# Pacing the first DMAs of a hybrid decoder step: four transfers under way at the start

## The chip, the cores and the metric

The kernel is one launch on the eight cores of one Trainium2 chip. The metric is device time in microseconds (us) of the slowest core; a lower number is better. All work is in f32. The eight cores run the same program on different rows of the prompt and share nothing while they run.

## What is computed

One layer of a hybrid decoder, for 1024 prompt tokens and 8 sequences of 4 sampled tokens, model width 1024. A combined input projection feeds a sliding-window attention (group A) and a gated short convolution (group B); then come an output projection, an MLP of width 4096 with squared ReLU, and a gated per-layer embedding.

```python
def decoder_layer(x, p, ...):
    h = rmsnorm(x, g_mix_norm)
    z = h @ w_in
    q, k, v, b_gate, c_gate, hc = jnp.split(z, SPLITS, axis=-1)
    ...
    x = x + mixed @ w_o
    hm = rmsnorm(x, g_mlp_norm)
    x = x + jnp.square(jax.nn.relu(hm @ w_up)) @ w_down
    gate = jax.nn.sigmoid(rmsnorm(x, g_ple_norm) @ w_ple_gate)
    x = x + gate * (p @ w_ple)
```

Each core takes 128 prompt tokens, the 128 before them (for the attention window) and 4 sampled tokens: 260 columns. Every core needs every weight.

## The kernel before

Activations lie with features on the 128 partitions and tokens along the free axis, so a weight tile of 128x128 is the stationary operand and the tokens stream past it. The work of TensorE is a fixed list of units: first `k` and `v` for each of the eight feature tiles of x (they need all 260 columns), then `q`, the convolution's `c`, `h` and `b`, the embedding `p`, the output projection, `up`, `dn` and `gt`. PE runs the list in its order and waits on semaphores for what a unit needs.

All loads are issued by SyncE (SP) on one queue, in the order of the code:

- `x_first` (x row 0, with a table of gains in front; 282 KB) and seven `x_rest` transfers (x rows 1 to 7; 258 KB each). A "row" here is one feature tile of x with the two weight tiles for `k` and `v` that belong to it. Each has its own semaphore, `x_landed[k]`, which counts 16 when the transfer is complete. ACT squares the row, DVE multiplies it by the gain (the tile `h`), and PE does its four matmul passes for `k` and four for `v`.
- ten weight blocks of 512 KB, one transfer each (`w_alone`, blocks 0 to 9, semaphores `alone_landed[c]`). Block 0 is the first quarter of `q`, block 1 the second, and so on. Between them stand small tables (`const`, `attn`, `smp`).
- the rest of the weights in pairs of blocks of 1 MB (`in_w`), with two more small loads. The 12 pairs of the ring `weights` are filled without a wait; from there on each pair waits for `seg_done`, which says that PE has left the place.

```python
            sp.dma_start(x_row(0), ins["x_first"]).then_inc(x_landed[0], 16)
            for k in range(1, KT):
                sp.dma_start(x_row(k), ins["x_rest"][k - 1]).then_inc(x_landed[k], 16)
```

In the texts below x0 to x7 are the transfers of the x rows and c0 to c3 those of weight blocks 0 to 3.

Of the kernel before, what the change touches and what calls it, by code (L numbers as in the profile page):

```python
# [24 lines left out]
KT = D // P  # L25
# [89 lines left out]
WARM_UP = 10  # L115

ALONE = 10

BANKS = 3
B3, B4, B5, B6, B7 = 3, 4, 5, 6, 7  # L120
# [22 lines left out]
def layer(nc, ins, outs):  # L143
    ctx = ExitStack()
    with ctx:
# [97 lines left out]
        x_landed = [sem(f"x_landed{k}") for k in range(KT)]  # L243
# [3 lines left out]
        w_landed = [sem(f"w_landed{s}") for s in range(RING)]  # L247
        alone_landed = {c: sem(f"alone_landed{c}") for c in range(ALONE)}
        seg_done = sem("seg_done")
# [35 lines left out]
        def chunk(c):  # L285
            return weights[:, (c // 2) % RING, c % 2, :]

        def wait_landed(eng, c, t):
# [4 lines left out]
            elif t == 0:  # L293
                if c < ALONE:
                    eng.wait_ge(alone_landed[c], 16)
                else:
                    eng.wait_ge(w_landed[c // 2 % RING], 16 * (c // 2 // RING + (c // 2 % RING >= ALONE // 2)))

        def wait_taken(eng, kind, n):

            if kind in "kv":
                eng.wait_ge(kv_taken[kind], 1)
            else:
                eng.wait_ge(bank_free[UNIT[kind, n] % BANKS], UNIT[kind, n] // BANKS + 1)
# [22 lines left out]
        @block.sync  # L327
        def _(sp):


            def x_row(k):
                first, last = VEC_COLS + k * X_ROW if k else 0, VEC_COLS + k * X_ROW + T + KV_COLS
                return x_rows[:, first:last]

            sp.dma_start(x_row(0), ins["x_first"]).then_inc(x_landed[0], 16)  # L335
            for k in range(1, KT):
                sp.dma_start(x_row(k), ins["x_rest"][k - 1]).then_inc(x_landed[k], 16)  # L337
            small = {1: [(const_in[:, :], "const", const_landed)],
                     3: [(attn_in[:, :], "attn", attn_landed), (smp_in[:, :], "smp", attn_landed)],
                     5: [(w_p[:, 0:1024], "w_p", wp_landed[0])],  # L340
                     6: [(p[:, :], "p_t", p_landed), (w_p[:, 1024:2048], "w_p_rest", wp_landed[1])]}
            for pair in range(CHUNKS // 2):
                if pair >= RING:

                    sp.wait_ge(seg_done, CHUNK_DONE[2 * (pair - RING) + 1])
                if pair < ALONE // 2:
                    for c in (2 * pair, 2 * pair + 1):
                        sp.dma_start(chunk(c), ins["w_alone"][c]).then_inc(alone_landed[c], 16)  # L348
                else:
                    sp.dma_start(weights[:, pair % RING, :, :], ins["w"][pair - ALONE // 2]).then_inc(w_landed[pair % RING], 16)  # L350
                for dst, src, landed in small.get(pair, []):
                    sp.dma_start(dst, ins[src]).then_inc(landed, 16)

            sp.wait_ge(rope_done, 1)
            sp.dma_start(outs["k_t"], roped[:, MAIN]).then_inc(stored, 16)
            wait_taken(sp, "v", 0)
            sp.dma_start(outs["v_t"], v_z[:, MAIN]).then_inc(stored, 16)
            sp.wait_ge(u_made, 1 + 2 * CT)
            sp.dma_start(outs["u_t"], u[:, :, :]).then_inc(stored, 16)
            sp.dma_start(outs["k_old"], ins["k_old"]).then_inc(stored, 16)  # L360
            sp.dma_start(outs["v_old"], ins["v_old"]).then_inc(stored, 16)
            for n in range(KT):
                sp.wait_ge(y_made, n + 1)
                sp.dma_start(outs["y_t"][:, n, :], x2[:, n, :]).then_inc(stored, 16)
            sp.wait_ge(stored, 16 * (5 + KT))
# [580 lines left out]
def lay_out(inputs):  # L946
# [30 lines left out]
    w = np.concatenate(stream)  # L977
    alone, w = w[:ALONE], w[ALONE:]
    w = np.ascontiguousarray(w.reshape(-1, 2, P, CHUNK).transpose(0, 2, 1, 3))
# [60 lines left out]
```

## Time and profile before

| | us |
|---|---|
| median of 3 runs | 207.56 (207.29 to 207.78) |
| the profiled execution, its own time | 207.17 |
| its span on the slowest core (first to last instruction) | 205.4 |
| spans of the eight cores | 204.3 to 205.4 |
| TensorE busy (matmul row) | 199.8 |

The profiled execution's time lies 1.8 us over its span and 0.39 us under the median of the runs. Times in the rows below are counted from the start of the span of the core named; where none is named it is core 3, which shares the longest span with core 0. Matmul ends in the trace are modelled, so waits of PE are best read from the weight loads (PEld), which are the first thing that a unit does.

### The profile page before, as it was taken

The numbers are of one execution on the slowest core, as the hardware profiler recorded it, in microseconds if no ns is written. First come the engines' busy times: TensorE is split into PE (matmuls) and PEld (weight loads), VectorE is DVE, ScalarE is ACT, GpSimd is POOL, SyncE is SP. The second block draws the span as 40 slices with busy tenths as digits, with TensorE's granted clock in tenths as the row PEclk, the third lists the DMA queues.
The fourth block names the chain that finished last, engine by engine and source line by source line (L and its number), as shares of the span: only waits on it lengthen the run. The fifth ranks groups of instructions, "written<-read, shape, count | busy, mean of one in ns | idle before, by whom it ended". The sixth has DMA issues, their size and how long they took to land.

```text
span 205.4 us, 4097 instructions; the slowest of 8 cores (204.3 to 205.4 us)
## 1 busy us (share of the span) xinstructions
PE 199.8 (97%) x1697; PEld 195.3 (95%) x1697; DVE 78.4 (38%) x256; ACT 34.4 (17%) x94; POOL 29.0 (14%) x76
## 2 busy tenths in 40 slices
PE   7989999999999999999999999999999999999993
PEld 7868998999799999999999999999999999999993
DVE  1535774999465733322333332410110011011553
ACT  4311203983610410000000000000000000000421
POOL 3000152113434740000000000000110111011000
PEclk9999999999999999999999999999999999999999
DMA  6999999999999999999999999999999950000011
GB/s 158 259 276 344 326 336 340 320 357 333 337 332 327 341 340 345 325 351 327 354 340 346 341 337 332 332 349 324 319 345 337 337 211 3 0 0 3 13 54 40
DMA packets 11202, 55.41 MB, mean 270 GB/s; under 512 B 1280, under 2 KB 2832, under 8 KB 5680
## 3 DMA queue, kind: packets, MB, share of 16 engines
q1 hardware_dynamic: 11184, 55.15, 80.7%
q8 instruction: 13, 0.21, 0.4%
q14 instruction: 5, 0.04, 0.1%
HBM read 54.20 MB, written 1.08 MB: 269 GB/s over the span
## 4 chain that ended last, share of the span: by engine, by line
PE 89%; DMA 6%; SPq 2%; DVE 0%; issue 0%; ACT 0%
PE banks L515 85%; DMA weights<-in_w_alone 6%; SPq L337 1%; PE banks L415 1%; PE banks L442 1%; SPq L348 1%; PE banks L428 0%; PE banks L395 0%; PE banks L374 0%; PE banks L391 0%; PE banks L448 0%; SPq L335 0%; ACT sigm L618 0%; DVE sigm L915 0%; DVE t_scaled L906 0%
## 5 line engine op out<-in xcount | busy, mean ns | idle before, releaser
L515 PE MATMUL banks<-x1g,weights 128*128 128x132 f32 x512 | 58.0, 276 | 0.0
L515 PEld LDWEIGHTS banks<-x1g,weights 128*128 128x128 f32 x512 | 57.8, 190 | 0.0
L515 PE MATMUL banks<-sq,weights 128*128 128x132 f32 x512 | 57.8, 276 | 0.0
L515 PEld LDWEIGHTS banks<-sq,weights 128*128 128x128 f32 x512 | 57.7, 190 | 0.0
L515 PE MATMUL banks<-h,weights 128*128 128x132 f32 (+1 forms) x256 | 30.8, 279 | 1.2 <-DMA weights<-in_w_alone 1.2
L515 PEld LDWEIGHTS banks<-h,weights 128*128 128x128 f32 x256 | 29.8, 190 | 2.0 <-DMA weights<-in_w_alone 1.8
L896 DVE TENSOR_SCALAR relu<-banks 128x132 f32<-128x132 f32 x32 | 9.4, 295 | 37.7 <-PE banks L515 37.7
L612 ACT ACTIVATE x2g<-x,x_rows 128x132 f32<-128x132 f32 x8 | 3.2, 405 | 112.0 <-DVE x L902 112.0
L900 DVE TENSOR_TENSOR t_scaled<-banks,rvar 128x132 f32<-128x132 f32 x8 | 2.4, 295 | 51.4 <-PE banks L515 51.4
L515 PE MATMUL banks<-x2g,weights 128*128 128x132 f32 x128 | 14.7, 276 | 0.0
L515 PEld LDWEIGHTS banks<-x2g,weights 128*128 128x128 f32 x128 | 14.6, 190 | 0.0
L898 DVE TENSOR_TENSOR sq<-relu 128x132 f32<-128x132 f32 x32 | 9.4, 295 | 1.1
L691 POOL TENSOR_TENSOR norm_sum<-x 128x132 f32<-128x132 f32 x1 | 0.4, 405 | 63.0 <-DVE x L902 63.0
L694 POOL TENSOR_TENSOR norm_new<-x 128x132 f32<-128x132 f32 x7 | 2.8, 406 | 44.2 <-DVE x L902 44.2
L515 PE MATMUL banks<-h,x_rows 128*128 128x260 f32 x32 | 7.9, 410 | 0.0
L515 PEld LDWEIGHTS banks<-h,x_rows 128*128 128x128 f32 x32 | 6.5, 210 | 1.2 <-issue 0.2
L515 PE MATMUL banks<-mix_c,weights 128*128 128x132 f32 x64 | 7.5, 276 | 0.0
L515 PE MATMUL banks<-mix_a,weights 128*128 128x132 f32 x64 | 7.4, 276 | 0.0
L515 PEld LDWEIGHTS banks<-mix_c,weights 128*128 128x128 f32 x64 | 7.4, 190 | 0.0
L515 PEld LDWEIGHTS banks<-mix_a,weights 128*128 128x128 f32 x64 | 7.3, 190 | 0.0
L696 POOL TENSOR_TENSOR norm_sum<-norm_sum,norm_new 128x132 f32<-128x132 f32 x14 | 6.5, 463 | 1.1
L716 DVE TENSOR_SCALAR h<-x_rows 128x260 f32<-128x260 f32 x8 | 2.8, 355 | 7.7 <-DMA x_rows<-in_x_first 4.2
(160 smaller groups left out, 150.5 us busy)
## 6 DMA issues: line engine op xcount, KB each, us to landing
weights<-in_w SPq DMA_DIRECT2D x43, 1024.0 KB, 19.0
weights<-in_w_alone SPq DMA_DIRECT2D x10, 512.0 KB, 14.7
x_rows<-in_x_rest SPq DMA_DIRECT2D x7, 258.0 KB, 6.3
out_y_t<-x SPq DMA_DIRECT2D x8, 66.0 KB, 1.6
w_p<-in_w_p SPq DMA_DIRECT2D x1, 512.0 KB, 19.5
w_p<-in_w_p_rest SPq DMA_DIRECT2D x1, 512.0 KB, 18.4
x_rows<-in_x_first SPq DMA_DIRECT2D x1, 282.0 KB, 3.3
out_u_t<-u SPq DMA_DIRECT2D x1, 272.0 KB, 7.6
```

Of the source, the lines that this page charges most:

```text
L337: sp.dma_start(x_row(k), ins["x_rest"][k - 1]).then_inc(x_landed[k], 16)
L348: sp.dma_start(chunk(c), ins["w_alone"][c]).then_inc(alone_landed[c], 16)
L415: e = pe.matmul(banks[:, SCORE_BANKS[2 * i + g], e_ * 2 * WIN:(e_ + 1) * 2 * WIN], roped[rows, q0:q0 + OWN], roped[rows, 0:2 * WIN], start ...
L442: e = pe.matmul(banks[rows, B6, :], v_t[:, s, rows], p_t[:, g, s, :], start=(s == 0), stop=(s == 1))
L515: e = pe.matmul(bank, w, operand(kind, k), start=(i == 0 and first), stop=(last and part is None))
L612: act.activation(x2g[:, n, :], x2[:, n, :], ACT.Copy, scale=vec[:, V_PLE + n:V_PLE + n + 1])\
L694: pool.tensor_tensor(norm_new[:, n % 2, :], src[:, n, :], src[:, n, :], ALU.mult).then_inc(squared, 1)
L696: pool.tensor_tensor(norm_sum[:, :], norm_sum[:, :], norm_new[:, n % 2, :], ALU.add).then_inc(sums, 1)
L716: dve.tensor_scalar(h[:, k, :], x[:, k, :], vec[:, V_MIX + k:V_MIX + k + 1], None, ALU.mult).then_inc(h_made, 1)
L896: dve.tensor_scalar(relu[:, n % 2, :], out, 0.0, None, ALU.max).then_inc(free, 1)
L898: dve.tensor_tensor(sq[:, n, :], relu[:, n % 2, :], relu[:, n % 2, :], ALU.mult).then_inc(sq_made, 1)
L900: dve.tensor_tensor(t_scaled[:, n % 2, :], out, rvar1[:, :], ALU.mult).then_inc(free, 1)
```

## The change

Eight waits are added to SP's program and nothing else. A transfer of x rows 4 to 7 is issued only when the row four places ahead has landed (x4 waits for x0, x5 for x1, x6 for x2, x7 for x3). Weight blocks 0 to 3 follow the same pattern: c0 waits for x4, c1 for x5, c2 for x6, c3 for x7. Everything behind c3 is issued as before, without such a wait.

```diff
@@ -115,6 +115,7 @@
 ALONE = 10
+PACE = 4
 
@@ -334,6 +335,8 @@
             sp.dma_start(x_row(0), ins["x_first"]).then_inc(x_landed[0], 16)
             for k in range(1, KT):
+                if k >= PACE:
+                    sp.wait_ge(x_landed[k - PACE], 16)
                 sp.dma_start(x_row(k), ins["x_rest"][k - 1]).then_inc(x_landed[k], 16)
...
@@ -345,6 +348,8 @@
                 if pair < ALONE // 2:
                     for c in (2 * pair, 2 * pair + 1):
+                        if c < PACE:
+                            sp.wait_ge(x_landed[KT - PACE + c], 16)
                         sp.dma_start(chunk(c), ins["w_alone"][c]).then_inc(alone_landed[c], 16)
```

The start of SP's program before, with the waits that each issue carries (no row here carries one; `x7` at the end of a row is a count of seven issues):

```order
L335 DMA x_rows<-in_x_first 128x564
L337 DMA x_rows<-in_x_rest 128x516 x7
L348 DMA weights<-in_w_alone 128x1024 x4
L352 DMA const_in<-in_const 128x520
L348 DMA weights<-in_w_alone 128x1024 x4
```

The same place of SP's program in the changed kernel, whose lines stand one to five further down:

```order
L336 DMA x_rows<-in_x_first 128x564
L340 DMA x_rows<-in_x_rest 128x516 x3
L340 DMA x_rows<-in_x_rest 128x516 [waits x_landed0]
L340 DMA x_rows<-in_x_rest 128x516 [waits x_landed1]
L340 DMA x_rows<-in_x_rest 128x516 [waits x_landed2]
L340 DMA x_rows<-in_x_rest 128x516 [waits x_landed3]
L353 DMA weights<-in_w_alone 128x1024 [waits x_landed4]
L353 DMA weights<-in_w_alone 128x1024 [waits x_landed5]
L353 DMA weights<-in_w_alone 128x1024 [waits x_landed6]
L353 DMA weights<-in_w_alone 128x1024 [waits x_landed7]
L357 DMA const_in<-in_const 128x520
L353 DMA weights<-in_w_alone 128x1024 x4
```

The order of the issues is the same; eight of them now carry a wait for a landing, and all that stands behind them on SP is behind those waits too. The instructions of the other engines are the same as before, in the same order.

## Rows read from the trace of the kernel before

**Rows 1.** Spans of cores 0, 3 and 5, with the mean granted TensorE clock:
```profile
core 0: 205.4 us, clock 1.000
...
core 3: 205.4 us, clock 0.999
...
core 5: 204.3 us, clock 0.999
```

**Rows 2.** Chain that ended last, core 3: start us, us, what:
```profile
6.03 12.86 DMA weights<-in_w_alone
...
77.63 112.95 PE banks L515 x1004
```

**Rows 3.** Waits of PE and of its weight loads on transfers, core 3, whole span: total, times, longest:
```profile
PE banks L515 <- DMA weights<-in_w_alone: 1.2, 2, 0.8
PEld banks L515 <- DMA weights<-in_w_alone: 1.8, 2, 1.2
```

**Rows 4.** Timeline of PE's weight loads, core 3: start, length, what, idle before it:
```profile
11.40 1.61 PEld L515 LDWEIGHTS banks<-h,x_rows 128*128 128x128 f32 x8 [0.18 <-issue]
14.23 0.52 PEld L515 LDWEIGHTS banks<-h,weights 128*128 128x128 f32 x4 [1.22 <-DMA weights<-in_w_alone]
...
18.94 1.87 PEld L515 LDWEIGHTS banks<-h,weights 128*128 128x128 f32 x16 [0.59 <-DMA weights<-in_w_alone]
```

**Rows 5.** Timeline of SP, core 3: x1 to x7, c0 to c3, `const`:
```profile
1.26 3.25 SPq L337 DMA_DIRECT2D x_rows<-in_x_rest  x7
4.55 2.59 SPq L348 DMA_DIRECT2D weights<-in_w_alone  x4
7.18 0.68 SPq L352 DMA_DIRECT2D const_in<-in_const  x1
```

**Rows 6.** DMA issues one by one, core 3: x0 to x7, c0, c3, `const`; last, us to landing:
```profile
x_rows<-in_x_first SPq DMA_DIRECT2D x1, 282.0 KB, 3.3
x_rows<-in_x_rest SPq DMA_DIRECT2D x1, 258.0 KB, 3.2
x_rows<-in_x_rest SPq DMA_DIRECT2D x1, 258.0 KB, 5.2
x_rows<-in_x_rest SPq DMA_DIRECT2D x1, 258.0 KB, 5.3
x_rows<-in_x_rest SPq DMA_DIRECT2D x1, 258.0 KB, 6.3
x_rows<-in_x_rest SPq DMA_DIRECT2D x1, 258.0 KB, 6.4
x_rows<-in_x_rest SPq DMA_DIRECT2D x1, 258.0 KB, 7.3
x_rows<-in_x_rest SPq DMA_DIRECT2D x1, 258.0 KB, 7.5
weights<-in_w_alone SPq DMA_DIRECT2D x1, 512.0 KB, 9.6
weights<-in_w_alone SPq DMA_DIRECT2D x1, 512.0 KB, 13.5
const_in<-in_const SPq DMA_DIRECT2D x1, 260.0 KB, 13.6
```

**Rows 7.** Stretches of core 3: engines' busy us, then granted clock, DMA share, GB/s:
```profile
2.00:4.00 2.00, 2.00 (x11) 2.00 (x10) 0.00 (x0) 0.29 (x2) 0.56 (x3) 1.00 0.95 272
4.00:6.00 2.00, 2.00 (x10) 1.90 (x10) 0.67 (x2) 0.74 (x2) 0.00 (x0) 1.00 0.82 161
...
8.00:12.00 4.00, 4.00 (x20) 3.35 (x19) 2.58 (x9) 1.68 (x4) 0.00 (x0) 1.00 1.13 307
...
40.00:150.00 110.00, 110.00 (x970) 108.39 (x969) 45.04 (x152) 15.49 (x48) 17.16 (x41) 1.00 1.00 337
```

**Rows 8.** Core 0: timeline of DVE at x3 and x7:
```profile
8.63 0.36 DVE L716 TENSOR_SCALAR h<-x_rows 128x260 f32<-128x260 f32 x1 [1.23 <-DMA x_rows<-in_x_rest]
...
13.53 0.36 DVE L716 TENSOR_SCALAR h<-x_rows 128x260 f32<-128x260 f32 x1 [2.27 <-DMA x_rows<-in_x_rest]
```

**Rows 9.** Core 0: timeline of PE's weight loads for x7 and for c0:
```profile
14.00 0.74 PEld L515 LDWEIGHTS banks<-h,x_rows 128*128 128x128 f32 x4 [1.53 <-DMA x_rows<-in_x_rest]
14.79 0.60 PEld L515 LDWEIGHTS banks<-h,weights 128*128 128x128 f32 x4
```

## Prediction

> **What bounds the kernel now.** I read the spans of the cores first: cores 0 and 3 set the time with 205.4 us, and the quickest, core 5, needs 1.1 us less [rows 1]. The chain of waits of core 3 says what kind of program this is: a transfer of a weight block that ends at 6.03 + 12.86 = 18.89 us, and from there PE alone, of which one piece runs 112.95 us without a break [rows 2]. The list of waits confirms it: over the whole span PE's weight loads wait for a transfer twice, 1.8 us in all [rows 3], and the timeline puts both at the start, 1.22 us before block c0 at 14.23 and 0.59 before c2 at 18.94 [rows 4]. So this kernel is a start of some 14 to 19 us that transfers set, and then a PE that never waits for a transfer again, at a granted clock of 1.00 [rows 7] (2.4 GHz, the higher of its two levels). Whatever moves the first weights by 1 us moves the end by 1 us, unless it stays below those waits.
>
> Which transfer counts differs by core. On core 3 the last x row is worked off by 13.0 (11.40 + 1.61) and PE then waits for c0. On core 0 x7 came late: DVE takes it at 13.53 [rows 8], PE waits 1.53 us for it, and c0 is there when x7's work is done at 14.74, with no wait ahead of 14.79 [rows 9]. Two different waits lead to the same span, so both x7 and c0 have to be followed.
>
> **Landings before.** SP issues x0 at 0.81, x1 to x7 from 1.26 on, one every 3.25/7 = 0.46 us, c0 to c3 from 4.55 on and `const` at 7.18 [rows 5]. (x0's issue: 0.45 before x1's by the same pace.) With the times to landing [rows 6] this gives, on core 3: x0 4.1, x1 4.5, x2 6.9, x3 7.5, x4 9.0, x5 9.5, x6 10.9, x7 11.6, c0 14.2; c1 lies between c0 and c2, about 15.5; c2 18.9, c3 20.1 (issued at 6.6), `const` 20.8. They land in the order of issue. A transfer that finds little ahead of it needs 3.2 to 3.3 us (x0, x1), and the later ones take longer because they queue. x7's 7.5 us is thus mostly queue, and issuing it later costs nothing as long as the queue ahead of it is not empty when it gets there. That is the question on which the change turns.
>
> **The waits, one by one.** The new bound on each paced transfer is the landing of the one four places ahead plus the time that a transfer needs with little ahead of it. For an x row I take x0's 3.3 us. A weight block is 230 KB larger than x0, which at the 337 GB/s of the long stretch [rows 7] is 0.7 us more, so 4.0. Where the bound lies before the old landing, the queue still covers the wait, and the difference is the cover:
>
> x4: 4.1 + 3.3 = 7.4 against 9.0, cover 1.6. x5: 4.5 + 3.3 = 7.8 against 9.5, cover 1.7. x6: 6.9 + 3.3 = 10.2 against 10.9, cover 0.7. x7: 7.5 + 3.3 = 10.8 against 11.6, cover 0.8. c0: 9.0 + 4.0 = 13.0 against 14.2, cover 1.2. c1: 9.5 + 4.0 = 13.5 against about 15.5, cover 2.0. c2: 10.9 + 4.0 = 14.9 against 18.9, cover 4.0. c3: 11.6 + 4.0 = 15.6 against 20.1, cover 4.5.
>
> All eight are covered, the thinnest, x6 and x7, by 0.7 and 0.8 us. On core 0 x3 lands at 8.6 and x7 at 13.5 [rows 8]: 8.6 + 3.3 = 11.9, cover 1.6. The wait instructions themselves are eight more on SP, which does nothing else then; even at a tenth of an issue each (0.05 us) they stay inside these covers.
>
> **What is queued behind the waits.** SP is held in order, so `const` and blocks c4 on now go out after c3, which waits for x7: c3 at 11.65, `const` at about 11.65 + 2.59/4 = 12.3 instead of 7.18, 5.1 us later. It landed at 20.8; 12.3 + 3.3 = 15.6, cover 5.2. From there SP issues a block every 0.65 us (2.59 for four) while a block takes 512 KB / 337 GB/s = 1.5 us to move, so SP runs ahead again. On core 0 c3 goes out at 13.55 and is bound to 17.6. PE starts on c0 there at 14.79 and on core 3 needs 18.35 - 14.23 = 4.1 us from c0 to the point where it stands waiting for c2 (18.94 less 0.59); c2 and then c3 come after that, so c3 is not wanted before 18.9. Cover 1.3 or more. A row that lands late thus holds back SP, but nothing that PE wants soon.
>
> **Sum.** Removed: nothing. Added on the path: 0 us for the eight waits, 0 for `const` and the blocks behind, since each has a cover named above. On the profiled execution's own terms that is 207.17 + 0 = 207.2; that execution lay 0.39 under the median of the runs, so for a median I write 207.5. The unknown cost is the time of a refill in a loaded queue, and its two ends come from rows: 3.3 us (x0, nothing ahead) and 5.2 us (x2, third in line). I take the lower, since in the paced queue three other transfers are still moving while a new one starts up, and its start-up lies beside them.
>
> **The rivals.**
>
> *Slower: a refill takes longer than the queue covers.* The place is the first hand-over, x2 to x6 and x3 to x7, then x4 to c0. x2 took 5.2 us although only two rows lay ahead of it, and landed 2.4 us after x1. If a refill in the loaded stretch takes 5.2 us, x6 lands at 6.9 + 5.2 = 12.1 (1.2 later), x7 at 12.7 (1.1 later) and c0 at 9.0 + 5.2 + 0.7 = 14.9 (0.7 later); x7's work takes 11.6 to 13.0 = 1.4, done at 14.1, so c0 decides and core 3 ends 0.7 later: 207.5 + 0.7 = 208.2. It begins to show where a refill takes more than 4.0 us (x6) and costs at the end from 4.5 (c0). For it: x2 itself. Against it: x2's 5.2 contains the time of two rows ahead of it, so it isn't a start-up time alone. The Trainium skill speaks for this rival (DMA: Bandwidth & Descriptors, section Latency and other measured facts): an HBM access takes 0.2 us on average and 2 us at high load. By that a refill would take up to 3.3 + 1.8 = 5.1 us, an estimate, and the end would come at about 208.1. No row here shows a single access; x2's 5.2 us is what would fit it.
>
> *Faster: the deep queue itself is what slows the start.* From 4 to 6 us the DMA moves 161 GB/s, after 272 before and against 307 from 8 to 12 [rows 7]. In those two us SP issues x7 and the first blocks back to back [rows 5]; in the changed kernel SP is still from 2.6 to 4.1 and again from about 5.1 to 6.9. If issuing, or the number of waiting transfers, causes the dip, then at 272 GB/s those 2 us would move 222 KB more, worth 222/337 = 0.7 us. c0 would land at 13.5, PE's 1.22 us of waiting shrinks by 0.7, and x7 on core 0 comes earlier as well: 207.5 - 0.7 = 206.8. Against it: SP goes on issuing between 7.18 and 12 us, where the rate is 307.
>
> *The change doesn't hold anything that matters.* Since landings are in order, c0 to c3 do not overtake the x rows now, so there is little for the pacing to protect; this is the forecast itself, seen from the other side. Behind c3 all is issued unpaced, so the limit of four holds only up to about 11.6 us.
>
> **How the numbers follow.** No change within 0.2% (0.4 us, about what a measurement of this kernel can tell from no change): 0.50; its own range is 207.1 to 207.9. Slower by a refill of 4.5 to 5.2 us and more: 0.28, 207.9 to 208.4. Faster by a quicker start: 0.22, 206.6 to 207.1. I put slower ahead of faster because thin covers of 0.7 and 0.8 us are measured, while the cause of the dip is a guess. The range of 206.8 to 208.2 leaves out about the outer third of each of the two rivals. Predicted is 207.5.
>
> **What the profile after would show.** On SP, waits on x_landed before x4 to c3, x4 going out at about 4.1, x7 at 7.5, c0 at 9.0, c3 at 11.6. Times to landing of x4 to x7 fall from 6.3 to 7.5 us to between 4 and 5, that of c0 from 9.6 to about 5.2, with the landings themselves in place (x7 about 11.6, c0 about 14.2 on a core like core 3). PE's wait ahead of c0 stays near 1.2 us or goes over to x7. If x6 and x7 land a us later and DMA GB/s falls between 8 and 12 us, the slower rival is right; if GB/s between 4 and 6 rises well over 161 and c0 lands before 13.7 on most cores, the faster one is. The prediction is wrong too if a late block behind c3 makes PE wait after 19 us, where it now never waits.

## The result and the profile after

The changed kernel is slower: 210.16 us (median of six runs, 209.52 to 210.93) against 207.49 us before (six runs taken beside them, 207.29 to 208.17). The ratio is 1.0124, interval 1.0106 to 1.0142, so about 2.6 us. The forecast was 207.5 in a range of 206.8 to 208.2; it was wrong.

In many runs some cores were held at a granted clock near 0.87 whatever the kernel (times near 233 us), so the ratios leave those runs out, and beside them I give the median span over all cores whose mean clock was above 0.95, called *full-clock cores*. By that measure before is at 204.7 us (214 spans) and the changed kernel at 206.95 (48 spans), so an ordinary core loses 2.25 us, and the slowest of eight a little more.

Spans of three cores of the profiled execution after (its own time is 210.54 us), to hold beside [rows 1]:

```profile
core 0: 207.7 us, clock 1.000
core 1: 208.8 us, clock 0.989
...
core 3: 205.9 us, clock 1.000
```

Every core is longer than before; the mean span of the eight went from 204.8 to 206.8. The chain of waits that ends last, on core 1 (start us, us, what), answers to [rows 2]:

```profile
0.81 2.81 DMA x_rows<-in_x_first
3.63 6.08 DMA x_rows<-in_x_rest
9.73 7.06 DMA weights<-in_w_alone
...
81.02 112.95 PE banks L520 x1004
```

Before, one transfer of a weight block that was issued at 6.03 stood at the head of the chain. Now three transfers stand there end to end: x0, then x4, which had to wait for x0, then c0, which had to wait for x4. On this core the paced transfers have become the critical path, and c0 lands at 16.79. The piece of PE that runs without a break is 112.95 us as before.

The timeline of SP on core 3 (x1 to x7, c0 to c3, `const`) answers to [rows 5]:

```profile
1.26 7.27 SPq L340 DMA_DIRECT2D x_rows<-in_x_rest  x7
8.86 4.80 SPq L353 DMA_DIRECT2D weights<-in_w_alone  x4
13.70 0.43 SPq L357 DMA_DIRECT2D const_in<-in_const  x1
```

The DMA issues one by one on the same core (x4, x6, x7, c0, `const`; last, us to landing) answer to [rows 6]:

```profile
x_rows<-in_x_rest SPq DMA_DIRECT2D x1, 258.0 KB, 4.3
...
x_rows<-in_x_rest SPq DMA_DIRECT2D x1, 258.0 KB, 5.2
x_rows<-in_x_rest SPq DMA_DIRECT2D x1, 258.0 KB, 5.1
weights<-in_w_alone SPq DMA_DIRECT2D x1, 512.0 KB, 6.0
...
const_in<-in_const SPq DMA_DIRECT2D x1, 260.0 KB, 7.1
```

The times to landing did fall, x6 from 7.3 to 5.2 us and c0 from 9.6 to 6.0, but less than the issues moved back. Read issue by issue on all eight cores, the mean landings are:

| us | x4 | x5 | x6 | x7 | c0 | c1 | c2 | c3 |
|---|---|---|---|---|---|---|---|---|
| before | 9.2 | 9.9 | 10.7 | 12.0 | 14.0 | 15.4 | 17.4 | 18.8 |
| after | 9.2 | 10.2 | 11.7 | 13.2 | 15.6 | 17.1 | 19.2 | 20.8 |
| issue to landing after | 5.1 | 5.0 | 4.3 | 4.8 | 6.4 | 6.8 | 7.4 | 7.6 |

x4 is where it was, x6 and x7 are 1.0 and 1.1 us late, c0 1.6 and c3 2.0. The stretches of core 3 (engines' busy us, then granted clock, DMA share, GB/s) show when the time is lost, beside [rows 7]:

```profile
2.00:4.00 2.00, 2.00 (x12) 2.00 (x10) 0.00 (x0) 0.29 (x2) 0.55 (x3) 1.00 0.91 192
4.00:6.00 2.00, 2.00 (x12) 1.76 (x12) 0.71 (x2) 0.84 (x2) 0.00 (x0) 1.00 0.98 224
8.00:12.00 4.00, 3.58 (x16) 2.50 (x14) 2.01 (x6) 1.26 (x3) 0.00 (x0) 1.00 1.00 165
40.00:150.00 110.00, 110.00 (x969) 108.40 (x969) 45.56 (x153) 15.92 (x50) 17.25 (x41) 1.00 1.00 332
```

Between 8 and 12 us the rate is 165 GB/s instead of 307; over the eight cores the mean fell from 305 to 207. Those 4 us move about 400 KB less, which at the rate of the long stretch is 1.2 us. In the long stretch PE is busy throughout, as before.

What PE makes of it is best seen on core 1, in the timeline of the weight loads for x7 and for c0 (in brackets the idle time ahead), beside [rows 4] and [rows 9]:

```profile
15.41 0.74 PEld L520 LDWEIGHTS banks<-h,x_rows 128*128 128x128 f32 x4 [2.42 <-DMA x_rows<-in_x_rest]
16.83 0.94 PEld L520 LDWEIGHTS banks<-h,weights 128*128 128x128 f32 x4 [0.68 <-DMA weights<-in_w_alone]
```

PE stands 2.42 us for x7 and 0.68 more for c0. Over the eight cores PE's weight loads wait 3.4 us for transfers on the mean, against 1.7 before.

A third wait comes later, and it hangs on a transfer that carries no new wait but stands behind those that do: the small table `smp` (8.4 KB), which goes out behind block 7. POOL waits for it, and what POOL makes goes through DVE and ACT into a statistic (`stat_s`) that PE needs for the attention. On core 5 before, POOL's start and the weight load that uses the statistic:

```profile
26.68 0.19 POOL L662 COPY u<-attn_in 128x8 f32<-128x8 f32 x1 [2.89 <-DMA smp_in<-in_smp]
```
```profile
32.94 1.60 PEld L415 LDWEIGHTS banks<-roped 64*128 64x128 f32 x16
```

The same two after:

```profile
29.22 0.19 POOL L667 COPY u<-attn_in 128x8 f32<-128x8 f32 x1 [3.40 <-DMA smp_in<-in_smp]
```
```profile
35.44 1.60 PEld L420 LDWEIGHTS banks<-roped 64*128 64x128 f32 x16 [0.77 <-ACT stat_s L556]
```

`smp` lands at 28.9 on the mean of the cores instead of 26.9. On seven of the eight cores the statistic begins 5.9 to 6.0 us after POOL's start, and on six PE waits 0.1 to 0.8 us for it (before on two, 0.1 and 0.5). So it is not c0 alone that is late: the whole stream of transfers from c0 on lands 1.6 to 2.2 us later on the mean, and PE meets that at several places.

Back on core 1, which has no such third wait, two stretches show a smaller loss that follows the wait for x7 and c0:

```profile
12.00:16.00 4.00, 1.96 (x10) 1.40 (x9) 0.95 (x3) 0.42 (x1) 0.00 (x0) 1.00 0.97 271
16.00:20.00 4.00, 3.73 (x16) 3.13 (x15) 0.68 (x2) 0.48 (x1) 0.00 (x0) 0.57 0.97 279
```

After a stretch in which PE was busy for half of the time, the granted clock of the next is 0.57, which is mostly the lower of its two levels, 1.2 GHz, and PE does 16 matmuls there where the other cores do 29 to 38. Before, cores go from the landing of c0 to their end in 190.5 to 191.2 us; core 1 needs 208.8 - 16.8 = 192.0, so by this estimate 0.8 to 1.5 us of its span is the clock. Of the 48 spans of the changed kernel 2 show a mean clock of 0.99 or less, and each is the slowest of its execution; the other 46 alone have a median of 206.9, so the clock is not what makes an ordinary core slower.

### The profile page after: what moved, and what is told of

Same layout as the page of the kernel before. It is cut to its first block, busy times and chain, and to the rows that moved or that the text cites. A ratio compares the mean times of both kernels' runs of the same rounds, so it can differ in the third digit from the quotient of the medians.

```text
span 208.8 us, 4097 instructions; the slowest of 8 cores (205.9 to 208.8 us)
## 1 busy us (share of the span) xinstructions
PE 201.5 (96%) x1697; PEld 196.1 (94%) x1697; DVE 78.6 (38%) x256; ACT 34.5 (17%) x94; POOL 29.0 (14%) x76
## 4 chain that ended last, share of the span: by engine, by line
PE 90%; DMA 8%; DVE 0%; ACT 0%; issue 0%
PE banks L520 86%; DMA weights<-in_w_alone 3%; DMA x_rows<-in_x_rest 3%; DMA x_rows<-in_x_first 1%; PE banks L420 1%; PE banks L447 1%; PE banks L433 0%; PE banks L387 0%; PE banks L400 0%; PE banks L379 0%; PE banks L396 0%; PE banks L453 0%; ACT sigm L623 0%; DVE sigm L920 0%; DVE t_scaled L911 0%; DVE x L922 0%
## 5 line engine op out<-in xcount | busy, mean ns | idle before, releaser
L520 PE MATMUL banks<-h,weights 128*128 128x132 f32 (+1 forms) x256 | 31.6, 284 | 0.3 <-DMA weights<-in_w_alone 0.3
L520 PEld LDWEIGHTS banks<-h,weights 128*128 128x128 f32 x256 | 30.8, 195 | 1.0 <-DMA weights<-in_w_alone 0.7
L520 PEld LDWEIGHTS banks<-x2g,weights 128*128 128x128 f32 x128 | 14.6, 190 | 0.0
L520 PE MATMUL banks<-h,x_rows 128*128 128x260 f32 x32 | 8.4, 404 | 2.6 <-DVE h L721 2.5
L520 PEld LDWEIGHTS banks<-h,x_rows 128*128 128x128 f32 x32 | 6.0, 202 | 4.8 <-DMA x_rows<-in_x_rest 3.8
## 6 DMA issues: line engine op xcount, KB each, us to landing
w_p<-in_w_p SPq DMA_DIRECT2D x1, 512.0 KB, 16.5
```

The source lines that it names most:

```text
L520: e = pe.matmul(bank, w, operand(kind, k), start=(i == 0 and first), stop=(last and part is None))
```

## The experiments

The theory after the result, called *late refill* here: a transfer that is issued when the one four places ahead has landed takes 4.3 to 6.4 us to land (x4 to c0), more than the prediction's 3.3 and 4.0, and with c0 the whole start moves. Rivals: the wait instructions or the pause of SP as such cost the time; the clock does; only one of the two groups of waits does.

**One pause.** All eight waits look at x0, so that SP stops once, until about 4.1 us, and then issues everything at once.

```diff
-                    sp.wait_ge(x_landed[k - PACE], 16)
+                    sp.wait_ge(x_landed[0], 16)
...
-                            sp.wait_ge(x_landed[KT - PACE + c], 16)
+                            sp.wait_ge(x_landed[0], 16)
```

> The same eight wait instructions in the same places, but all on the landing of x0: SP pauses once, from about 2.6 to 4.1 us, and then issues everything without a stop. Refill theory: no change, 207.3 to 207.9, since more than a us of queued rows is still ahead when the issues go on. If the wait instructions or a late SP as such cost the time: about 210, as in the changed kernel.

Measured: the full-clock cores are at 204.85 us (22 spans), 0.15 over before; the recorded times give no ratio. c0 lands at 14.1 on the mean, as before (14.0). The head of the chain of core 1, and then its stretch from 8 to 12 us:

```profile
0.81 2.66 DMA x_rows<-in_x_first
5.55 9.11 DMA weights<-in_w_alone
```
```profile
8.00:12.00 4.00, 3.37 (x15) 2.33 (x15) 2.42 (x9) 1.61 (x4) 0.00 (x0) 1.00 0.93 284
```

c0 is issued at 5.55 and lands at 14.66, with most of its 9.11 us in the queue. Eight waits and a pause until x0 is in cost about 0.15 us, and the rate nearly holds (284 here, 307 before and 188 after on the same core). So what costs is not the wait instructions but that each waits for a later landing.

**Half of the change each.** First only x4 to x7 wait, and c0 to c3 go out behind x7 without a wait; then only c0 to c3 wait.

```diff
                     for c in (2 * pair, 2 * pair + 1):
-                        if c < PACE:
-                            sp.wait_ge(x_landed[KT - PACE + c], 16)
```

> Only x4 to x7 wait for the row four places ahead; c0 to c3 are issued without a wait. Refill theory (four transfers do not cover the time from a landing to the first bytes of the next transfer, so the queue runs dry at each hand-over): the first hand-over stays, x6 and x7 land about 1.0 us late as in the changed kernel and c0 follows x7 directly, so about 1.0 to 1.5 us slower than before (208.5 to 209.0). Weight theory (the harm is done by holding back the weight blocks, the x rows are covered): no change, 207.3 to 207.8.

```diff
             for k in range(1, KT):
-                if k >= PACE:
-                    sp.wait_ge(x_landed[k - PACE], 16)
```

> Only c0 to c3 wait, for x4 to x7; the x rows are issued at once. Refill theory: one hand-over instead of two, c0 lands about 0.6 to 1.2 us late, 208.1 to 208.7, x7 in its old place. Weight theory: the whole loss, about 210.

Neither run gives a ratio, so the first was repeated.

> Only x4 to x7 wait for the row four places ahead; c0 to c3 go out without a wait, behind x7. Late-refill theory: x6 and x7 1.0 us late as in the whole change, c0 about 0.8 late because it queues behind them at once, ratio 1.003 to 1.006, so less than half of the loss of the whole change. Rival, that the lost bandwidth at the x rows is all of it: the loss of the whole change, 1.010 to 1.014.

The repeat gives none either. By the full-clock cores the x rows alone cost 1.55 us (206.25, 28 spans) and 1.4 in the repeat (206.1, 32 spans), the blocks alone 1.7 (206.4, 16 spans). Each half is worth well over half of the whole 2.25, so they don't add. The 0.3 to 0.6% that late refill gave to the x rows in the repeat was too little; it is about 0.7% (1.4 to 1.55 of 204.7), between the two theories. For the blocks it gave 0.6 to 1.2 us and was too low as well, though c0 was 0.6 late as it said: what it left out shows at `smp`, which lands 1.9 us late with the blocks alone and 1.35 in the repeat of the rows, and for whose statistic PE waits up to 1.1 and 1.3 us on the full-clock cores. In that repeat x6 lands at 11.4, x7 at 13.0 and c0 at 14.8 on the mean, and core 1 reads, in its waits (total, times, longest) and its stretch:

```profile
PEld banks L518 <- DMA x_rows<-in_x_rest: 3.2, 3, 1.3
PEld banks L518 <- DMA weights<-in_w_alone: 0.2, 1, 0.2
```
```profile
8.00:12.00 4.00, 3.49 (x16) 2.96 (x16) 2.66 (x8) 1.68 (x4) 0.00 (x0) 1.00 0.88 189
```

With the blocks alone it is the other wait, in the chain of core 1:

```profile
2.66 6.72 DMA x_rows<-in_x_rest
9.39 6.68 DMA weights<-in_w_alone
```

All x rows are in place there (x7 at 11.7 on the mean), and c0, issued when x4 is in, needs 6.68 us on this core with only x5 to x7 ahead of it (5.2 on the mean, landing at 14.6).

**How many under way.** The same change with PACE at 6, 5, 3 and 1.

```diff
-PACE = 4
+PACE = 6
```

> Six transfers under way instead of four (x6, x7 wait for x0, x1; c0 to c5 for x2 to x7). Refill theory: the cover grows by two rows, some 2 us, and the loss goes to 0 to 0.4 us: 207.4 to 207.9. If any wait for a landing in this stretch costs, whatever its depth: about 209.5 to 210.

> Six transfers under way, on another occasion, since the first time four cores of the chip ran at a lower clock throughout. Refill theory: c0 to c3 land where they land before, 0 to 0.3 us either way, and the time is within 0.2% of before. If waits cost at any depth: 0.5 to 1 us slower.

> Five under way instead of four. Late-refill theory: with the issue-to-landing times measured at four under way (x6 4.3 us, x7 4.8, c0 6.4, means of the eight cores) and the landings of before (x1 4.5, x2 7.0, x3 8.1), x6 is bound to 8.8, x7 to 11.8 and c0 to 14.5, against 10.7, 12.0 and 14.0 before: only c0 is late, by 0.5 us, so a ratio of 1.000 to 1.004. Rival, that a queue held below its full depth is slower whatever the depth: a loss near that of four under way, 1.008 to 1.013.

> Three under way. Late-refill theory: x5 waits for x2 (7.0 + 4.3 = 11.3), x6 for x3 (8.1 + 4.3 = 12.4), x7 for x4 (about 9 + 4.8 = 13.8), c0 for x5 (11.3 + 6.4 = 17.7): c0 about 3.7 us later than before, 2 us behind four under way, ratio 1.015 to 1.025. Rival, that a transfer's time is only the share of the same bandwidth among those under way: with three instead of four under way each takes three quarters of the time, landings as at four under way, ratio 1.010 to 1.014.

> One transfer under way: x1 to x7 each wait for the row ahead, c0 waits for x7. It measures the disputed price by itself, a transfer with nothing else in the queue: by the forecast's terms 3.3 us for a row and 4.0 us for c0, so x7 lands at 4.1 + 7 x 3.35 = 27.6 and c0 at 31.6, some 17 us slower than before. By the slower rival's 5.2 and 5.9 us, x7 lands at 40.9 and c0 at 46.8, some 32 us slower.

| under way | median span of full-clock cores | against before | c0 lands (mean) | `smp` lands (mean) | GB/s from 8 to 12 us (mean of eight) |
|---|---|---|---|---|---|
| no limit (before) | 204.7 (214 spans) | | 14.0 | 26.9 | 305 |
| 6 | 204.8 (82) | +0.1 | 13.9 | 27.3 | 312 |
| 5 | 205.5 (82) | +0.8 | 14.0 | 28.1 | 286 |
| 4 (the change) | 206.95 (48) | +2.25 | 15.6 | 28.9 | 207 |
| 3 | 207.8 (28) | +3.1 | 15.7 | 29.9 | 206 |
| 1 | 219.1 (8) | +14.4 | 26.5 | 41.2 | 102 |

The first run with six gives no ratio (its full-clock cores are at 204.7, 16 spans), the repeat is clear: 1.0011, interval 0.9992 to 1.0029. Its row in the table is the repeat's. Five gave 1.0034, interval 0.9933 to 1.0134, which decides nothing by itself; the spans put it at a loss of 0.8 us. Late refill had c0 0.5 late with five; c0 is in place, but c2 and c3 land 0.7 and 1.0 us late and `smp` 1.2, and on core 0 PE waits 1.7 us for c2. For three and one there is no ratio. In the table the loss goes with the landing of `smp` (one trace each) to within 0.4 us in every row, and not with that of c0. The stretch of core 1 from 8 to 12 us with six under way:

```profile
8.00:12.00 4.00, 3.93 (x18) 2.93 (x17) 2.68 (x8) 1.68 (x4) 0.00 (x0) 1.00 0.98 308
```

The same with five:

```profile
8.00:12.00 4.00, 4.00 (x19) 3.47 (x20) 2.80 (x9) 1.68 (x4) 0.00 (x0) 1.00 1.00 286
```

And with three:

```profile
8.00:12.00 4.00, 3.68 (x17) 2.63 (x15) 1.90 (x6) 1.17 (x3) 0.00 (x0) 1.00 0.91 172
```

The last number of each row falls from 308 to 172 GB/s, with 307 before and 188 with four on this core. That the loss goes with the depth speaks for late refill and against a cost of pacing as such. But one of its numbers failed: at three under way it had c0 at 17.7, by the refill times of four, and c0 landed at 15.7, hardly later than with four. The refill got quicker as less was under way (x6 3.9 us, x7 4.2, c0 5.2), so it depends on the load and is not a constant. The rival, a share of the same bandwidth, got that landing nearly right but not the span: three cost 0.85 us more than four. `smp` lands 0.9 later than with four, and the mean clock was at or under 0.995 in 9 of its 28 spans against 2 of 48; which of the two sets the difference was not told apart.

With one under way the price of a transfer stands alone; the forecast's price gave some 17 us of loss, and 14.4 came. The chain of core 1 (x0, x1, x2, x7, c0):

```profile
0.81 2.83 DMA x_rows<-in_x_first
3.66 2.60 DMA x_rows<-in_x_rest
6.28 2.69 DMA x_rows<-in_x_rest
...
19.59 2.63 DMA x_rows<-in_x_rest
22.24 3.39 DMA weights<-in_w_alone
```

And 16 us of it on core 3:

```profile
4.00:20.00 16.00, 10.88 (x32) 6.84 (x31) 3.47 (x11) 2.50 (x7) 0.00 (x0) 0.75 0.34 99
```

A lone row needs 2.6 to 2.7 us (x1 to x7, means of eight cores), less than the 3.3 that the prediction took. So the price of a transfer with nothing ahead was not underestimated; what was wrong is to use it where three others are ahead.

**The clock.** The changed kernel, with extra matmuls on PE behind the x rows 3 to 7 whose results nothing reads, to keep PE busy where it waits.

```diff
+                if kind == "v" and tiles[0][2] >= 3:
+                    for _ in range(4 if part is None else 2):
+                        pe.matmul(banks[:, B5, 0:P], ones[:, :], ones[:, :], start=True, stop=True)
```

> The changed kernel with extra matmuls on PE (their result is not used) that fill its waits: two behind each of x rows 3 to 6, four behind row 7. If the clock that fell on one core of the changed kernel is a main part of its loss, the slowest core gains about 1.3 us and the loss halves, to about 1.3 us over before. If the late landings are the loss, clocks go to 1.00 on all cores and the time stays within 0.5 us of the changed kernel, 2.0 to 2.8 us over before.

Measured: ratio 1.0125, interval 1.0047 to 1.0203, 206.5 us by the spans (38), none of which shows a mean clock under 0.997. The loss stays, so the clock is not its main part. 206.95 - 206.5 = 0.45 us of it goes, but that is not the price of the clock: in the one trace c0 landed earlier (14.8 on the mean), and the extra matmuls hold PE as well (on core 1 nothing waits for c0, which lands at 14.2, and the core ends 191.7 us later, against 190.5 to 191.2 before).

**Two queues.** The kernel before, with x1, x3, x5 and x7 issued by ACT, as another way to get the first rows in sooner.

```diff
-            for k in range(1, KT):
+            for k in range(2, KT, 2):
                 sp.dma_start(x_row(k), ins["x_rest"][k - 1]).then_inc(x_landed[k], 16)
...
+            for k in range(1, KT, 2):
+                act.dma_start(x_row(k), ins["x_rest"][k - 1]).then_inc(x_landed[k], 16)
```

> The kernel before, with x1, x3, x5 and x7 issued from ACT instead of SP, so that two queues are filled at once and the issues of the rows end at about 2.7 instead of 4.5 us. If gaps between one queue's transfers make the start slow, the 161 GB/s from 4 to 6 us rise, x7 and c0 land 0.5 to 1 us earlier and the time falls by 0.3 to 1 us. If the rate of the start has another cause: no change within 0.4 us.

Measured: ratio 1.0122, interval 1.0007 to 1.0237; median span 205.45 (42 spans). Neither expectation held. The dip from 4 to 6 us is smaller (224 GB/s against 163, mean of eight), but from 2 to 4 us the rate is lower (219 against 266), and rows land in pairs and the first pair late, at about 5.9 on the mean where x0 and x1 came at 4.2 and 4.8. c0 comes at 14.5 on the mean and at 16.5 on core 1, whose waits read:

```profile
PEld banks L515 <- DMA weights<-in_w_alone: 3.0, 1, 3.0
PEld banks L515 <- DMA x_rows<-in_x_rest: 1.2, 1, 1.2
```

PE stands 3.0 us in one piece for c0. The Trainium skill (DMA: Bandwidth & Descriptors, section Issuing engines are not separate DMA queues) says that a second issuing engine saves only sequencer time. This run agrees: from 2 to 6 us the two together moved 221 GB/s against 214. At 1.0122 it cost more than it saved; part of that may be the clock, whose mean is at or under 0.995 in 7 of the 42 spans.

No version beat the kernel before.

## Why the prediction was wrong

**The step that failed** is the price of a refill. The prediction bounded it from 3.3 to 5.2 us for a row, took "the lower, since in the paced queue three other transfers are still moving while a new one starts up, and its start-up lies beside them", and added 0.7 for a block. Measured (means of eight cores) are 5.1 for x4, 5.0 for x5, 4.3 for x6, 4.8 for x7 and 6.4 for c0. In its own sum, with the mean landings of before: x6 is bound to 7.0 + 4.3 = 11.3 and x7 to 8.1 + 4.8 = 12.9, that is 0.6 and 0.9 after their old landings (the rest of their 1.0 and 1.1 is that x2 and x3 themselves came 0.4 and 0.2 later), and c0 to 9.2 + 6.4 = 15.6, which is 1.6 late and where it landed. The covers of 0.7, 0.8 and 1.2 us were not there.

The rows of before could have warned of it. On core 3 four places in the full queue were 4.8 us apart (x0 to x4), 4.0 (x2 to x6), 4.1 (x3 to x7) and 5.3 (x4 to c0). That spacing is what a refill may take before it costs, and the covers set 3.3 and 4.0 against it. At 3.3 us, four rows of 258 KB are 320 GB/s, where the row for 4 to 6 us read 161. A price taken with nothing ahead gives no cover in a loaded stretch; x2, with two rows ahead, had taken 5.2, more than the spacing of x6 and x7.

**A second step** that failed is the 0 "for `const` and the blocks behind, since each has a cover named above". `const` itself came 2.0 us later on the mean (21.6 instead of 19.6; core 3, where it kept its place, is the exception), so its cover of 5.2 was not there either, though PE is not seen waiting for it. For `smp` no cover was named. It had none: on core 5 before, ACT's statistic behind it ended at 32.88 and PE used it at 32.94. It came 2.0 us late, and PE's waits for the statistic grew from 0.1 to 0.3 us on the mean. The prediction had this sign in its list, a late block behind c3 that makes PE wait after 19 us. The list of waits on transfers on which it relied [rows 3] can't show `smp`, since PE waits for it only through POOL and ACT.

**The slower rival** had the mechanism and the place. Its price of 5.2 gave x6 1.2 and x7 1.1 late; measured 1.0 and 1.1. For c0 it gave 0.7, and 1.6 came: a block behind three rows needs 6.4, not 5.9, and on the mean of the cores c0 came 4.8 us behind x4 before, not 5.2 as the prediction read it on core 3. Between its 208.2 and 210.16 the traces show four things: the 0.9 us more at c0; c2 and c3, whose covers of 4.0 and 4.5 were used up as well (they land 1.7 and 2.0 late on the mean, and on core 0 PE waits 0.3 us for c2 after 2.9 for c0); the waits for the statistic behind `smp`; and a wider spread of the cores, 205.9 to 208.8 instead of 204.3 to 205.4, with the clock of core 1 as one case of it. How much each gives of the median of the runs was not told apart.

The Trainium skill's 2 us for an HBM access at high load (DMA: Bandwidth & Descriptors, section Latency and other measured facts), from which 5.1 us for a refill was estimated, points the right way: the lone row's 2.6 to 2.7 us became 4.3 to 5.1 under load. No run shows a single access.

**The faster rival** fell. SP is still where it was said to be (from about 2.6 to 4.6 us on core 3), and the dip from 4 to 6 us is there all the same: 172 GB/s against 163 as the mean of eight cores, and 160 with one pause. So a dip is there with a short queue and with fewer issues, and what causes it stays open.

**The steps that held.** The waits cost next to nothing as instructions (0.15 us, one pause). x4 and x5 land in place within 0.4 us, though by luck: their refills took 5.1 and 5.0 us and not 3.3, which left none of the covers of 1.6 and 1.7. x4 and c0 went out where they were put (4.1 and 9.2 on the mean against 4.1 and 9.0); x7 was put at 7.5 and went out at 8.3, and c3 was put at 11.65 and went out at 13.2, because it waits for x7.

**What stays open** is why a refill under load takes so long. From 8 to 12 us the DMA engines of the changed kernel are counted busy for 0.95 of the time on the mean of the cores, against 1.01 before, yet move a third less. That share adds up the times of packets (it reads 1.13 in [rows 7]), so it can't tell engines that work from packets that wait. I could not tell apart whether the engines end their parts of a transfer at different times, so that a wait for the whole holds up those that are done, or whether all eight cores refilling in step load the memory in bursts. Letting a wait pass when half of a transfer is in would tell, but such a wait is a race and wasn't tried.

## What to carry to other kernels

Before pacing a queue by N, set two times side by side. One is the time between the landings of places k and k + N in the trace of the full queue, which is what a refill may take. The other is what a transfer takes with N - 1 others under way; a lone transfer's time is less than that. Here the first was 3.8 to 5.1 us for x4 to x7 and 4.8 for c0, and the second 4.3 to 5.1 and 6.4 (means of eight cores). Then follow every transfer behind the paced ones to the engine that needs it, small tables too. Here four transfers under way lost a third of the rate between 8 and 12 us and 1.2% of the time, five lost a little, six nothing. The transfers landed in the order of their issue before, so the pacing had nothing to protect; no run here shows a case in which it pays.

## What the runs showed of the hardware

- A lone row of 258 KB takes 2.6 to 2.7 us from issue to landing, a lone stream of them 99 GB/s (core 3, 4 to 20 us). The Trainium skill's fit of 2.0 us and the bytes over 436 GB/s (DMA: Bandwidth & Descriptors, section Anatomy of one DMA — SWDGE (gpsimd) path) is for another issuing engine; the estimate by it is 2.6 for such a row, which agrees, and 3.2 for a block of 512 KB.
- That block, the first of four issued close together at 22 us, took 3.2 to 3.5 us on cores 1, 2, 5 and 7 and 4.5 to 5.3 on cores 0, 3, 4 and 6, in one execution: one core of each pair of neighbours agrees with that fit and the other doesn't. No run shows why.
- The statistic behind the 8.4 KB of `smp` begins 5.9 to 6.0 us after POOL's start on seven of the eight cores of the changed kernel, and PE's weight loads wait up to 0.8 us for it: a small table behind a late stream can hold PE as a weight block does.
- Four under way and three under way move the same 206 to 207 GB/s between 8 and 12 us, five 286. The step lies between four and five, and a price per transfer that doesn't depend on the load can't give it.
- On core 1, PE was busy for 1.96 us from 12 to 16 us and the granted clock of the next 4 us was 0.57; on core 0 it was busy for 2.01 us in the same stretch and kept 1.00. Where the clock fell, it added an estimated 0.8 to 1.5 us to a wait of 3.1.
